# A two-block transformer kernel: merge gates by tanh at bank emptying, first branch gated on VectorE, compressed keys block-diagonal

## The chip, the cores and the metric

One core of a Trainium2 chip runs one program. The metric is the device time of an execution in microseconds, taken as the median of several runs. The engines are TensorE (PE; its weight loads are listed as PEld), VectorE (DVE), ScalarE (ACT), GpSimd (POOL) and SyncE (SP, which issues most DMAs). Products are written to eight PSUM banks of 512 float32 columns.

## What is computed

Two transformer blocks, one after the other, on 256 tokens of width 1024, in float32. Only the mixer of the first block is touched. Its lines that matter:

```
(dq, dk, dv, nq, kc_, vc_, ks_, vs_, kw_, vw_, ngate, mgate) = jnp.split(u @ w_in, split_at, axis=-1)
...
y_a = y_a.reshape(B, S, A_WIDTH) @ w_branch_a                     # differential attention, 4 heads of 128
...
k_cmp = compress(apply_rope(kv(kc_), c3, s3), cmp_pe_k, cmp_k_w1, cmp_k_w2)
o_c, o_s, o_w = nsa_attention(nq, k_cmp, v_cmp, k_sel, kv(vs_), k_win, kv(vw_))
y_b = g[:, :, 0] * o_c + g[:, :, 1] * o_s + g[:, :, 2] * o_w
y_b = y_b.reshape(B, S, B_WIDTH) @ w_branch_b
mg = jax.nn.sigmoid(mgate.astype(jnp.float32)).reshape(B, S, 2, D_MODEL).astype(u.dtype)
return (mg[:, :, 0] * y_a + mg[:, :, 1] * y_b) @ w_out
```

The scores of o_c are those of 8 query heads, in two groups of four that share a key head of 64, against 15 compressed keys per group.

## The kernel before

The 256 tokens are two tiles of 128 (index t, or q for queries), NT = 2. Every large product is made of three float32r products, high x high, low x high and high x low, accumulated in a bank (`products`, lines 470 to 472). ScalarE makes the high part of each weight unit (two rows of 128 by up to 512 columns) from the landed slab (`highs`, line 1074), VectorE the low part (`lows`, line 1700); inputs are split likewise out of the bank of a transpose (`split_high`, line 1085, `split_low`, line 1721). Four units are kept at a time: a new one is made when TensorE has used the one four before it for the second tile. Each product's name stands for its weights: kva, dq, kvb, dk, nq, dv, then mg0 to mg3 (the merge gates, four blocks of 512 columns: mg0 and mg1 for branch a, mg2 and mg3 for branch b), branch_a0 and 1, branch_b0 and 1, w_out0 and 1.

The order on each engine is written out by hand, one program per engine, and each engine runs its own queue in order. Semaphores tell when a bank is full (`full`) and emptied (`taken`). `walk` steps through a product's units on ScalarE and VectorE as `products` does on TensorE, and `advance` and `finish` place other work between the steps.

The start. The norm's inverse root `rms_x` comes from GpSimd; VectorE scales the rotation tables by it and rotates kva out of its bank, and a copy of ScalarE waits for that (line 1119).

The attention stage. 24 items (16 of them of the second attention) run beside the products mg0 to mg3 and branch_a: per item n, scores on TensorE, maximum on VectorE, exp on ScalarE, weights on VectorE, transposes on TensorE two items later, a copy on ScalarE, and values. Behind items 3 and 4 come the compressed scores (`cmp_scores`, line 708): eight matmuls per query tile, one per head, with 64 rows of the queries against the 15 keys of their group; a semaphore stands between the two groups. VectorE shifts them (`cmp_shift`). The banks of mg0 to mg3 are emptied by a ScalarE copy with the column `rms_x` as scale (line 1242), those of branch_a by a plain ScalarE copy into `xn` (line 1257).

The merge. Then ScalarE takes the sigmoid of the eight gate tiles of 128x512 in place (`merge_sigmoids`, line 1317), four before branch_b0's weight units and four between them. GpSimd multiplies branch a by its gate (line 2565), VectorE multiplies branch b, out of its bank, by its gate (line 1967) and adds both (line 1970). TensorE transposes the sum (`turn_merged`) as input of w_out. `out_added` adds w_out's bank to x (line 2008). GpSimd then opens the rows of the second block's conditioning (`ada_open`, line 2571).

Of the kernel before, what the change touches and what calls it, by code (L numbers as in the profile page):

```python
# [97 lines left out]
def build(nc, io, out):  # L98
# [40 lines left out]
    with ExitStack() as ctx:  # L139
# [9 lines left out]
        def tile(t):  # L149
            return slice(t * P, (t + 1) * P)  # L150
# [50 lines left out]
        def mb(name, shape, dtype=F32):  # L201
            return sb(name, shape, dtype, stack=mixer)
# [20 lines left out]
        kcd = mb("cmp_kT", [P, NC])  # L223
# [71 lines left out]
        x_sums, rms_x = [columns(2) for _ in range(NT)], [columns(1) for _ in range(NT)]  # L295
        sub_sums = [columns(4) for _ in range(NT)]
# [73 lines left out]
        heads_apart = sem("cmp_scores_first_half_done")  # L370
# [5 lines left out]
        pc_exp, sub_squared, sigmoids = sem("cmp_probs_exp_done"), sem("subln_squared"), sem("merge_sigmoids_done")  # L376
# [5 lines left out]
        rope_made, small_sums = sem("rope_products_made"), sem("lambda_sums_done")  # L382
        stack_made = sem("stacked_identity_made")
# [14 lines left out]
        xa_gated, ada_zero, set2 = sem("branch_a_gated"), sem("ada_zero"), sem("mixer2_constants_set")  # L398
# [25 lines left out]
        def tensor_program():  # L424
# [272 lines left out]
            def cmp_scores(q):  # L697
                key = ("cmp_scores", q)
                bank = fill_next(key, "aux")
                pe.wait_ge(keys_copied, 1)  # L700
                for t in range(NT):
                    taken(("nqT", t))
                for h in range(NSA_H):
                    rows = slice((h // HPG) * DH, (h // HPG + 1) * DH)
                    if h == HPG:
                        last.then_inc(heads_apart, 1)
                        pe.wait_ge(heads_apart, q + 1)
                    last = te.matmul(bank.ap[:, h * 16:h * 16 + NC], nqT[rows, h % HPG, tile(q)], kcd[rows, :],  # L708
                                     start=True, stop=True)
                filled(key, last)  # L710
# [353 lines left out]
        def scalar_program():  # L1064
# [156 lines left out]
            sc.activation(kcd[:, :], fills["cmp_kv"].ap[:, 0:NC], ACT.Copy).then_inc(keys_copied, 1)  # L1221
# [7 lines left out]
            def other_products():  # L1229
                for i in range(4):  # L1230
                    for n, _ in enumerate(walk(f"mg{i}", highs)):
# [4 lines left out]
                        if n % 4 == 3:  # L1236
                            key = (f"mg{i}", t)
                            full(key)
                            if i >= 2:
                                act.wait_ge(blocks_made, 8)  # L1240
                                act.wait_ge(fills["hidden", 1].emptied, fills["hidden", 1].taken)
                            sc.activation(mg[:, t, half(i)], fills[key].ap[:, :], ACT.Copy,
                                          scale=rms_x[t]).then_inc(fills[key].emptied, 1)
                        yield
                for i in range(2):
                    for n, _ in enumerate(walk(f"branch_a{i}", highs)):
                        t = n // 2
# [6 lines left out]
                        if n % 2 == 1:  # L1254
                            key = (f"branch_a{i}", t)
                            full(key)
                            sc.activation(xn[:, t, half(i)], fills[key].ap[:, :], ACT.Copy).then_inc(fills[key].emptied, 1)
# [54 lines left out]
            def merge_sigmoids(i, t):  # L1312
                for b in range(2):
                    gate = mg[:, t, half(2 * b + i)]
                    f = fills[f"mg{2 * b + i}", t]
                    act.wait_ge(f.emptied, f.taken)
                    sc.activation(gate, gate, ACT.Sigmoid).then_inc(sigmoids, 1)

            merge_sigmoids(0, 0)
            merge_sigmoids(0, 1)  # L1320
            chunk = walk("branch_b0", highs)
            advance(chunk, 3)
            merge_sigmoids(1, 0)
            advance(chunk, 1)
            merge_sigmoids(1, 1)
            finish(chunk)
# [353 lines left out]
        def vector_program():  # L1680
# [89 lines left out]
            own(last)  # L1770

# [106 lines left out]

            def other_products():
# [34 lines left out]
            def cmp_shift(q):  # L1914
                f, p_, s8 = fills["cmp_scores", q], pc[:, q, :, 0:NC], small[:, 16 + 16 * q:24 + 16 * q]
                full(("cmp_scores", q))
                sc = f.ap[:, 0:NSA_H * 16].rearrange("p (h c) -> p h c", h=NSA_H)[:, :, 0:NC]
                v.tensor_tensor(p_, sc, each(cmp_add[:, q, :]), ALU.add).then_inc(f.emptied, 1)
# [87 lines left out]
            def add_to_x(name, h, t, n_added):  # L2006
                full((f"{name}{h}", t))
                v.tensor_tensor(x[:, t, half(h)], fills[f"{name}{h}", t].ap[:, :], x[:, t, half(h)],
                                ALU.add).then_inc(x_added, 1)
                dve.wait_ge(x_added, n_added)  # L2010

            def out_added(h, t):
                add_to_x("w_out", h, t, NT * h + t + 1)
# [96 lines left out]
            def down_added(h, t):  # L2110
                add_to_x("down", h, t, 2 * NT + NT * h + t + 1)
# [354 lines left out]
        def gpsimd_program():  # L2466
# [56 lines left out]
            gp_.memset(vbd[:, :, :, :], 0.0)  # L2523
            gp_.memset(pc[:, :, :, :], 0.0).then_inc(cmp_zero, 1)
# [179 lines left out]
```

## Time and profile before

| | |
|---|---|
| runs (3) | median 768.65 us, 768.43 to 768.8 |
| the profiled execution | 767.21 us, its span 765.8 us |
| PE busy | 718.2 us (94%) |
| DVE busy | 502.5 us (66%) |
| ACT busy | 375.1 us (49%) |
| POOL busy | 89.8 us (12%) |
| mean granted clock of TensorE | 0.994 |

Times in rows are microseconds from the start of the span. In a timeline a row is a start, a duration, the engine, the line, the operation with what it writes and reads, the count, and in brackets the idle time before it with what ended it. Records of a pipelined engine overlap, so that a row of x16 is shorter than 16 durations; a float32 matmul leaves two records.

### The profile page before, as it was taken

What the parts mean: (1) busy time and instruction counts of PE and PEld (TensorE: products, weight loads), DVE (VectorE), ACT (ScalarE), POOL (GpSimd) and SP (SyncE); (2) the same over time, 40 slices, a digit from 0 to 9 for tenths busy, and PEclk for the clock granted to TensorE, in tenths of its full rate; (3) what the DMA queues carried; (4) which work ended last, traced back from release to release, by engine and by line L of the source; (5) the groups of instructions that cost most, each with busy time, mean ns of one, the idle gap of its engine ahead of it and who ended that gap; (6) DMA issues with size and microseconds to landing.
All of it is one profiled execution on the core that took longest, in us unless ns stands there. A gap on an engine that the chain in (4) does not pass through costs nothing.

```text
span 765.8 us, 9107 instructions
## 1 busy us (share of the span) xinstructions
PE 718.2 (94%) x3503; PEld 581.9 (76%) x3503; DVE 502.5 (66%) x746; ACT 375.1 (49%) x609; POOL 89.8 (12%) x119
## 2 busy tenths in 40 slices
PE   3899999999989999999999978998889999999996
PEld 3787887777867888888978757796667888888885
DVE  5765656656488787786668585766678755534634
ACT  4654546456745445344445435454535555633531
POOL 2541000200131100000000020001102212100000
PEclk9999999999999999999999999999999999999999
DMA  9868622233327697685767658463344965355411
GB/s 324 289 220 297 209 96 70 99 110 110 111 94 276 238 326 273 234 317 172 269 238 253 225 139 297 167 218 117 111 164 147 343 224 202 132 216 188 154 43 56
DMA packets 78715, 148.71 MB, mean 194 GB/s; under 512 B 3284, under 2 KB 13824, under 8 KB 78544
## 3 DMA queue, kind: packets, MB, share of 16 engines
q1 hardware_dynamic: 76464, 142.85, 53.4%
q0 software_dynamic: 1776, 4.58, 2.2%
q10 hardware_dynamic: 432, 0.70, 0.3%
q8 instruction: 28, 0.46, 0.3%
q14 instruction: 15, 0.12, 0.0%
HBM read 147.07 MB, written 1.05 MB: 193 GB/s over the span
## 4 chain that ended last, share of the span: by engine, by line
PE 75%; DVE 12%; ACT 6%; issue 4%; POOL 2%; DMA 1%; SPq 0%; DVEq 0%; ACTq 0%; POOLq 0%
PE bank L470 21%; PE bank L472 21%; PE bank L471 21%; DVE weights_low L1700 5%; PE bank L493 4%; ACT weights_high L1074 3%; PE bank L655 1%; DMA raw_weights<-in_w_in 1%; PE bank L690 1%; PE bank L764 1%; DVE uT_low L1721 1%; POOL stat L2480 1%; PE bank L657 1%; POOL merge_gates L2534 1%; PE bank L708 1%
## 5 line engine op out<-in xcount | busy, mean ns | idle before, releaser
L1700 DVE TENSOR_TENSOR weights_low<-raw_weights,weights_high 128x1024 fp32r<-128x1024 f32 (+4 forms) x222 | 259.0, 1182 | 167.0 <-ACT weights_high L1074 163.9
L1074 ACT ACTIVATE weights_high<-raw_weights 128x1024 fp32r<-128x1024 f32 (+4 forms) x222 | 224.4, 1021 | 148.6 <-PE bank L472 143.4
L470 PE MATMUL bank<-weights_high,uT_high 128*128 128x512 f32 (+4 forms) x672 | 268.1, 399 | 12.7 <-DVE weights_low L1700 6.6
L472 PE MATMUL bank<-weights_low,uT_high 128*128 128x512 f32 (+4 forms) x672 | 256.1, 381 | 0.0
L471 PE MATMUL bank<-weights_high,uT_low 128*128 128x512 f32 (+4 forms) x672 | 255.3, 380 | 0.0
L470 PEld LDWEIGHTS bank<-weights_high,uT_high 128*128 128x128 f32 x672 | 127.5, 190 | 39.6 <-DVE weights_low L1700 10.6
L472 PEld LDWEIGHTS bank<-weights_low,uT_high 128*128 128x128 f32 x672 | 127.3, 189 | 24.0
L471 PEld LDWEIGHTS bank<-weights_high,uT_low 128*128 128x128 f32 x672 | 127.6, 190 | 21.7 <-issue 2.2
L470 PE MATMUL bank<-weights_high,hidden_high 128*128 128x512 f32 x216 | 86.0, 398 | 0.4 <-DVE weights_low L1700 0.4
L472 PE MATMUL bank<-weights_low,hidden_high 128*128 128x512 f32 x216 | 86.0, 398 | 0.0
L471 PE MATMUL bank<-weights_high,hidden_low 128*128 128x512 f32 x216 | 85.2, 395 | 0.0
L1994 DVE SCALAR_TENSOR_TENSOR ada_acc<-raw_weights,c_act,ada_acc 128x512 f32<-128x512 f32 x96 | 72.2, 752 | 2.1
L471 PEld LDWEIGHTS bank<-weights_high,hidden_low 128*128 128x128 f32 x216 | 40.6, 188 | 10.6 <-issue 0.5
L470 PEld LDWEIGHTS bank<-weights_high,hidden_high 128*128 128x128 f32 x216 | 40.6, 188 | 10.5 <-issue 1.1
L472 PEld LDWEIGHTS bank<-weights_low,hidden_high 128*128 128x128 f32 x216 | 40.5, 188 | 9.4
L493 PE MATMUL bank<-constants,xn 128*128 128x128 f32 x188 | 30.1, 284 | 18.2 <-DVE xn L1735 9.4
L493 PEld LDWEIGHTS bank<-constants,xn 128*128 128x128 f32 x188 | 23.5, 145 | 26.7 <-issue 8.9
L1273 ACT ACTIVATE rows_c_d<-bank,score_negmax 128x128 f32<-128x128 f32 (+1 forms) x48 | 19.8, 416 | 34.9 <-DVE score_negmax L1897 33.0
L1344 ACT ACTIVATE bank<-x 128x512 f32<-128x512 f32 x16 | 9.6, 602 | 52.4 <-DVE x L2359 30.4
L1085 ACT ACTIVATE uT_high<-bank 128x512 fp32r<-128x512 f32 x26 | 15.3, 593 | 38.6 <-PE bank L493 38.6
L2480 POOL TENSOR_TENSOR stat<-stat,minus_half 128x1 f32<-128x1 f32 (+2 forms) x11 | 9.3, 844 | 208.6 <-DVE stat L1727 164.3
L2621 POOL TENSOR_TENSOR xn<-xn 128x512 f32<-128x512 f32 x16 | 21.9, 1367 | 74.8 <-ACT xn L1632 74.8
(256 smaller groups left out, 587.3 us busy)
## 6 DMA issues: line engine op xcount, KB each, us to landing
raw_weights<-in_w_ff SPq DMA_DIRECT2D x32, 1024.0 KB, 5.3
raw_weights<-in_w_in SPq DMA_DIRECT2D x24, 1024.0 KB, 6.3
raw_weights<-in_w_ada SPq DMA_DIRECT2D x24, 1024.0 KB, 7.4
raw_weights<-in_w_gate SPq DMA_DIRECT2D x10, 1024.0 KB, 5.5
raw_weights<-in_w_up SPq DMA_DIRECT2D x10, 1024.0 KB, 5.4
raw_weights<-in_w_down SPq DMA_DIRECT2D x10, 1024.0 KB, 5.8
raw_weights<-in_w_out SPq DMA_DIRECT2D x8, 1024.0 KB, 5.1
raw_weights<-in_w_in SPq DMA_DIRECT2D x4, 528.0 KB, 6.0
```

Source lines behind the costliest of these rows:

```text
L470: te.matmul(dst, xh, wh, start=u["opens"] and j == 0, stop=False)
L471: te.matmul(dst, xl, wh, start=False, stop=False)
L472: last = te.matmul(dst, xh, wl, start=False, stop=u["closes"] and j == u["kn"] - 1)
L493: last = te.transpose(bank.ap[0:s.shape[1], i * P:i * P + s.shape[0]], s, ident[0:s.shape[0], 0:s.shape[0]])
L1074: sc.activation(high[:, at, 0:u["kn"] * u["n"]].rearrange("p (k n) -> p k n", k=u["kn"]), W.view(u["slab"])[:, u["at"]:u["at"] + u["kn"], ...
L1085: sc.activation(dst_h, src, ACT.Copy).then_inc(input_high, 1)
L1273: last = sc.activation(e[:, c, :], s[:, c, :], ACT.Exp, bias=nmax[:, n % 4, c:c + 1], accum_out=sums4[:, n % 4, c:c + 1])
L1344: return sc.activation(f.ap[:, :], x[:, t, half(h)], ACT.Square, scale=D ** -0.5, accum_out=sums[t][:, h:h + 1])
L1700: v.tensor_tensor(l, W.view(u["slab"])[:, u["at"]:u["at"] + u["kn"], :], h.bitcast(F32), ALU.subtract).then_inc(unit_low, 1)
L1994: v.scalar_tensor_tensor(sums, W.view(slab)[:, k % 4, :], c_act[:, k:k + 1], sums, ALU.mult, ALU.add).then_inc(ada_rows, 1)
L2480: gp_.tensor_tensor(cols, cols, minus_half[:, 0:n], ALU.pow).then_inc(inverse_rms, 1)
L2621: gp_.tensor_tensor(y, y, y, ALU.mult).then_inc(squared2, 1)
```

## The change

- The merge gates. A sigmoid is half of one plus the tanh of the half. When a bank of mg0 to mg3 is emptied, ScalarE now writes the tanh of the product times half of `rms_x` instead of a copy; two small VectorE operations make the halves. The eight sigmoids are gone. The one is added where a branch is multiplied by its gate, and the factor one half is applied when w_out's bank is added to x.
- Branch a. VectorE empties its banks (`first_gated`), one plus gate times bank, into `xn`, within the steps of branch_a. ScalarE's four copies and GpSimd's four products are gone. The merge waits for neither.
- Compressed keys. `kcd` becomes block-diagonal, 128 rows by 2 x 15 columns, with zeros from GpSimd and two ScalarE copies instead of one. A query tile takes four matmuls of 128 rows by 30 columns, one per pair of heads, and the semaphore between the groups is gone; VectorE reads the scores in their new order.

```
-        kcd = mb("cmp_kT", [P, NC])
+        kcd = mb("cmp_kT", [P, G, NC])
...
-                for h in range(NSA_H):
-                    rows = slice((h // HPG) * DH, (h // HPG + 1) * DH)
-                    if h == HPG:
-                        last.then_inc(heads_apart, 1)
-                        pe.wait_ge(heads_apart, q + 1)
-                    last = te.matmul(bank.ap[:, h * 16:h * 16 + NC], nqT[rows, h % HPG, tile(q)], kcd[rows, :],
-                                     start=True, stop=True)
+                for j in range(HPG):
+                    last = te.matmul(bank.ap[:, j * CPAD:j * CPAD + G * NC], nqT[:, j, tile(q)],
+                                     kcd[:, :, :].rearrange("p g c -> p (g c)"), start=True, stop=True)
...
-            sc.activation(kcd[:, :], fills["cmp_kv"].ap[:, 0:NC], ACT.Copy).then_inc(keys_copied, 1)
+            act.wait_ge(cmp_zero, 1)
+            for g in range(G):
+                rows = slice(g * DH, (g + 1) * DH)
+                last = sc.activation(kcd[rows, g, :], fills["cmp_kv"].ap[rows, 0:NC], ACT.Copy)
+            last.then_inc(keys_copied, 1)
...
-                            sc.activation(mg[:, t, half(i)], fills[key].ap[:, :], ACT.Copy,
-                                          scale=rms_x[t]).then_inc(fills[key].emptied, 1)
+                            act.wait_ge(half_scales, t + 1)
+                            sc.activation(mg[:, t, half(i)], fills[key].ap[:, :], ACT.Tanh,
+                                          scale=half_rms_x[t]).then_inc(fills[key].emptied, 1)
...
-                        if n % 2 == 1:
-                            key = (f"branch_a{i}", t)
-                            full(key)
-                            sc.activation(xn[:, t, half(i)], fills[key].ap[:, :], ACT.Copy).then_inc(fills[key].emptied, 1)
...
-            merge_sigmoids(0, 0)
-            merge_sigmoids(0, 1)
-            chunk = walk("branch_b0", highs)
-            advance(chunk, 3)
-            merge_sigmoids(1, 0)
-            advance(chunk, 1)
-            merge_sigmoids(1, 1)
-            finish(chunk)
+            finish(walk("branch_b0", highs))
...
             own(last)
+            for t in range(NT):
+                v.tensor_scalar(half_rms_x[t], rms_x[t], 0.5, None, ALU.mult).then_inc(half_scales, 1)
...
+            def first_gated(i, t):
+
+                f = fills[f"branch_a{i}", t]
+                full((f"branch_a{i}", t))
+                taken((f"mg{i}", t))
+                v.scalar_tensor_tensor(xn[:, t, half(i)], mg[:, t, half(i)], 1.0, f.ap[:, :], ALU.add,
+                                       ALU.mult).then_inc(f.emptied, 1)
...
                         if i == 1 and n < 2:
                             split_u(("yb", n, 0), n, 4)
+                        if n % 2 == 1:
+                            first_gated(i, n // 2)
                         yield
...
-                dve.wait_ge(sigmoids, 2 * (NT * i + t + 1))
-                v.tensor_tensor(gate, f.ap[:, :], gate, ALU.mult).then_inc(f.emptied, 1)
+                taken((f"mg{2 + i}", t))
+                v.scalar_tensor_tensor(gate, gate, 1.0, f.ap[:, :], ALU.add, ALU.mult).then_inc(f.emptied, 1)
                 taken((f"branch_b{i}", t))
-                dve.wait_ge(xa_gated, NT * i + t + 1)
+                taken((f"branch_a{i}", t))
                 v.tensor_tensor(xn[:, t, half(i)], xn[:, t, half(i)], gate, ALU.add).then_inc(merged, 1)
...
+                v.scalar_tensor_tensor(x[:, t, half(h)], fills[f"w_out{h}", t].ap[:, :], 0.5, x[:, t, half(h)],
+                                       ALU.mult, ALU.add).then_inc(x_added, 1)
...
+            gp_.memset(kcd[:, :, :], 0.0)
             gp_.memset(pc[:, :, :, :], 0.0).then_inc(cmp_zero, 1)
...
-            for i in range(2):
-                for t in range(NT):
-                    pool.wait_ge(sigmoids, 2 * (NT * i + t) + 1)
-                    taken((f"branch_a{i}", t))
-                    gp_.tensor_tensor(xn[:, t, half(i)], xn[:, t, half(i)], mg[:, t, half(i)], ALU.mult).then_inc(xa_gated, 1)
```

## Rows read from the trace of the kernel before

**Rows 1.** Part 4 of the page: the chain that ended last, shares by engine:

```profile
PE 75%; DVE 12%; ACT 6%; issue 4%; POOL 2%; DMA 1%; SPq 0%; DVEq 0%; ACTq 0%; POOLq 0%
```

**Rows 2.** Windows: PE, PEld, DVE, ACT, POOL busy (instructions), granted clock, DMA share, GB/s:

```profile
100.00:110.00 10.00, 9.88 (x57) 8.49 (x57) 5.85 (x16) 4.82 (x13) 0.00 (x0) 0.88 0.00 0
...
110.00:120.00 10.00, 9.59 (x52) 7.99 (x51) 8.19 (x22) 5.01 (x14) 0.00 (x0) 0.94 0.47 145
...
210.00:220.00 10.00, 8.34 (x43) 6.65 (x42) 9.71 (x12) 6.17 (x9) 6.61 (x6) 1.00 0.30 108
...
450.00:460.00 10.00, 7.88 (x34) 6.54 (x35) 7.99 (x13) 3.36 (x6) 1.39 (x3) 0.83 0.34 121
```

**Rows 3.** Timeline of TensorE, 104 to 117 us (start, duration, engine, line, operation, idle before):

```profile
104.35 2.18 PE L708 MATMUL bank<-cmp_kT,nsa_qT 64*128 64x15 f32 x16
...
107.25 0.40 PE L470 MATMUL bank<-weights_high,uT_high 128*128 128x512 f32 x1
...
108.16 0.63 PE L470 MATMUL bank<-weights_high,uT_high 128*128 128x512 f32 x1
...
116.89 0.71 PE L686 MATMUL bank<-projected,probsT 128*128 128x128 f32 x4 [0.41 <-ACT probsT L1298]
```

**Rows 4.** Timeline of TensorE near 74 us:

```profile
74.37 0.53 PE L564 MATMUL bank<-stacked_identity,cmp_hidden_parts 128*128 128x30 f32 x4
```

**Rows 5.** Timeline of VectorE, ScalarE, TensorE, GpSimd, 18 to 40 us:

```profile
18.65 0.33 DVE L1727 TENSOR_SCALAR stat<-stat 128x1 f32<-128x1 f32 x2
...
23.88 0.28 DVE L1783 TENSOR_TENSOR rows_c_d<-bank,sin 128x128 f32<-128x128 f32 x1
...
24.51 3.89 ACT L1074 ACTIVATE weights_high<-raw_weights 128x1024 fp32r<-128x1024 f32 x4
...
26.94 0.50 PE L470 MATMUL bank<-weights_high,uT_high 128*128 128x512 f32 x1 [2.14 <-DVE weights_low L1700]
...
39.27 0.15 POOL L2525 MEMSET merge_gates<- 128x64 f32 x1
```

**Rows 6.** Groups by line and form (count | busy us, mean ns | idle before):

```profile
L1242 ACT ACTIVATE merge_gates<-bank,stat 128x512 f32<-128x512 f32 x8 | 5.5, 686 | 2.4 <-PE bank L472 2.3
...
L1317 ACT ACT_TABLE_LOAD x1 | 1.3, 1283 | 0.0
...
L1487 ACT ACT_TABLE_LOAD x1 | 1.3, 1283 | 0.0
...
L1530 ACT ACT_TABLE_LOAD x1 | 1.3, 1283 | 4.0 <-DVE gate_columns L2276 4.0
...
L2004 DVE SCALAR_TENSOR_TENSOR row_b<-bank,row_b 128x512 f32<-128x512 f32 x2 | 1.4, 685 | 0.0
```

**Rows 7.** Timeline of TensorE, ScalarE, VectorE, 197 to 206 us:

```profile
197.17 0.66 PE L493 MATMUL bank<-constants,projected 128*128 128x128 f32 x4 [0.33 <-ACT projected L1308]
...
204.30 0.58 ACT L1257 ACTIVATE xn<-bank 128x512 f32<-128x512 f32 x1
...
203.12 2.53 DVE L1700 TENSOR_TENSOR weights_low<-raw_weights,weights_high 128x1024 fp32r<-128x1024 f32 x2 [1.16 <-ACT weights_high L1074]
...
205.85 0.39 PE L470 MATMUL bank<-weights_high,uT_high 128*128 128x512 f32 x1
```

**Rows 8.** Timeline of GpSimd, VectorE, TensorE, 208 to 222 us:

```profile
209.94 4.58 POOL L2565 TENSOR_TENSOR xn<-xn,merge_gates 128x512 f32<-128x512 f32 x2 [0.48 <-ACT merge_gates L1317]
...
208.29 1.71 DVE L1970 TENSOR_TENSOR xn<-xn,merge_gates 128x512 f32<-128x512 f32 x1 [0.15 <-POOL xn L2565]
...
211.36 2.03 DVE L1700 TENSOR_TENSOR weights_low<-raw_weights,weights_high 128x1024 fp32r<-128x1024 f32 x1 [0.22 <-ACT weights_high L1074]
...
214.02 1.04 DVE L1970 TENSOR_TENSOR xn<-xn,merge_gates 128x512 f32<-128x512 f32 x1
...
215.12 0.66 PE L493 MATMUL bank<-constants,xn 128*128 128x128 f32 x4 [1.66 <-DVE xn L1970]
...
221.93 0.47 PE L470 MATMUL bank<-weights_high,uT_high 128*128 128x512 f32 x1 [1.56 <-DVE uT_low L1721]
```

More of the change, by code:

```diff
@@ L295, in build @@
         x_sums, rms_x = [columns(2) for _ in range(NT)], [columns(1) for _ in range(NT)]
+        half_rms_x = [columns(1) for _ in range(NT)]
         sub_sums = [columns(4) for _ in range(NT)]
@@ L369, in build @@
         steps, values_done = sem("product_steps_done"), sem("values_done")
-        heads_apart = sem("cmp_scores_first_half_done")
         unit_high, input_high, scalar_own = sem("unit_high_done"), sem("input_high_done"), sem("scalar_own")
@@ L375, in build @@
         keys_copied = sem("cmp_keys_copied")
-        pc_exp, sub_squared, sigmoids = sem("cmp_probs_exp_done"), sem("subln_squared"), sem("merge_sigmoids_done")
+        pc_exp, sub_squared = sem("cmp_probs_exp_done"), sem("subln_squared")
         gate_logs, head_squares = sem("gate_logs_done"), sem("head_squares_done")
@@ L382, in build @@
         rope_made, small_sums = sem("rope_products_made"), sem("lambda_sums_done")
+        half_scales = sem("half_scales_done")
         stack_made = sem("stacked_identity_made")
@@ L397, in build @@
         cmp_zero, blocks_made, ya_done = sem("cmp_zero"), sem("cmp_blocks_made"), sem("branch_a_input_done")
-        xa_gated, ada_zero, set2 = sem("branch_a_gated"), sem("ada_zero"), sem("mixer2_constants_set")
+        ada_zero, set2 = sem("ada_zero"), sem("mixer2_constants_set")
         gained2, squared2 = sem("heads_gained"), sem("relu_squared")
@@ L1246, in other_products @@
                     for n, _ in enumerate(walk(f"branch_a{i}", highs)):
-                        t = n // 2
                         if i == 0 and n == 1:
@@ L1309, in scalar_program @@
             finish(other)
[L1312 to L1317, printed above, removed]
-            merge_sigmoids(0, 0)
-            merge_sigmoids(0, 1)
-            chunk = walk("branch_b0", highs)
-            advance(chunk, 3)
-            merge_sigmoids(1, 0)
-            advance(chunk, 1)
-            merge_sigmoids(1, 1)
-            finish(chunk)
+            finish(walk("branch_b0", highs))
             def split_merged(i, t):
@@ L1916, in cmp_shift @@
                 full(("cmp_scores", q))
-                sc = f.ap[:, 0:NSA_H * 16].rearrange("p (h c) -> p h c", h=NSA_H)[:, :, 0:NC]
-                v.tensor_tensor(p_, sc, each(cmp_add[:, q, :]), ALU.add).then_inc(f.emptied, 1)
+                sc = f.ap[:, 0:HPG * CPAD].rearrange("p (j c) -> p j c", j=HPG)[:, :, 0:G * NC]
+                sc = sc.rearrange("p j (g c) -> p g j c", g=G)
+                added = cmp_add[:, q, :].unsqueeze(1).unsqueeze(1).to_broadcast([P, G, HPG, NC])
+                v.tensor_tensor(p_.rearrange("p (g j) c -> p g j c", g=G), sc, added, ALU.add).then_inc(f.emptied, 1)
                 taken(("cmp_scores", q))
@@ L2004, in ada_scale @@
                 v.scalar_tensor_tensor(row, f.ap[:, :], 1.0, row, ALU.add, ALU.mult).then_inc(f.emptied, 1)
[L2006 to L2010, printed above, removed]
             def out_added(h, t):
-                add_to_x("w_out", h, t, NT * h + t + 1)
+                full((f"w_out{h}", t))
+                v.scalar_tensor_tensor(x[:, t, half(h)], fills[f"w_out{h}", t].ap[:, :], 0.5, x[:, t, half(h)],
+                                       ALU.mult, ALU.add).then_inc(x_added, 1)
+                dve.wait_ge(x_added, NT * h + t + 1)
                 dve.wait_ge(ffn_gain_landed, 16)
@@ L2110, in down_added @@
             def down_added(h, t):
-                add_to_x("down", h, t, 2 * NT + NT * h + t + 1)
+                full((f"down{h}", t))
+                v.tensor_tensor(x[:, t, half(h)], fills[f"down{h}", t].ap[:, :], x[:, t, half(h)],
+                                ALU.add).then_inc(x_added, 1)
+                dve.wait_ge(x_added, 2 * NT + NT * h + t + 1)
                 dve.wait_ge(final_gain_landed, 16)
```

## The prediction

> **What bounds the kernel now.** I read the chain of work that ended last first: TensorE holds 75% of it, VectorE 12%, ScalarE 6% [rows 1]. So an edit is worth time where it shortens TensorE's own queue or a wait in front of it, and nothing elsewhere. Then I read windows of 10 us over the stretches that the change touches [rows 2]. From 100 to 120 us (attention items beside the merge-gate products) TensorE is busy 9.88 and 9.59 of 10 us while ScalarE is busy about half: TensorE's queue is the bound there. The granted clock is 0.88 and 0.94 in these two windows, though, and 1.00 nearly everywhere else. From 210 to 220 us (branch b, merge, the output product) TensorE is busy 8.34 and VectorE 9.71: there VectorE is the bound. Last I read the timeline of each engine in these stretches, and at the start of the kernel.
>
> **Compressed scores.** Eight heads by two query tiles are two runs of 16 matmul records on TensorE, 2.18 us each (the second one's row stands for both) [rows 3]; no other matmul overlaps them. The change has four matmuls per tile, so 8 records, and no wait between two halves. Their form (128 rows by 30 columns) is not in this place, but elsewhere: four records of 128x30 take 0.53 us [rows 4], so eight take at most 1.06; at an unchanged 2.18/16 = 0.136 us per record they take 1.09. Saved per tile 1.1 us, for two 2.2 us; bounds 2.0 (a little more per record) and 2.6 (the 0.53 us hold the tail of the last record once, so that eight take some 0.9).
>
> Just behind the second run the clock falls. At 107.25 us a product matmul still lasts 0.40 us, at 108.16 us 0.63 [rows 3]. From the windows, 0.12 x 10 + 0.06 x 10 = 1.8 us of full clock are missing [rows 2], which is some 3.6 us at the 1.2 GHz level instead of 2.4. What TensorE did before it fell is the two runs of thin matmuls, 4.4 us between them, with six product matmuls and a few short ones in the middle. The only other stretch in the trace with a lower clock from there to the end, 450 to 460 us, has TensorE at 7.88 of 10 [rows 2], behind a norm chain that let it stand; it isn't touched. With half the thin work I expect the first fall to go. Worth: 0 if it stays, 1.8 if all of the missing clock returns; I take 1.6, since transposes and short records in that stretch don't all run twice as fast.
>
> What is late next in this stretch is the item chain over ScalarE and VectorE: its one visible stall is 0.41 us, probabilities copied late [rows 3]. As ScalarE idles half of the stretch [rows 2], I let 0.3 us of the gain be lost there. Sum of the stage: -2.2 - 1.6 + 0.3 = -3.5 us, bounds -1.5 and -4.4.
>
> The two key copies on ScalarE instead of one (64 partitions by 15), and the one more free dimension in the VectorE addition of 120 elements, lie beside product matmuls that keep TensorE full; each is at most 0.2 us, and costs that if the cover is gone. What GpSimd clears for them is cleared at about 39 us [rows 5].
>
> **The start.** Halving the scales adds two 128x1 operations on VectorE ahead of the first rotation. Two such operations in a row take 0.33 us [rows 5]. They are on the path: the rotation ends at 23.88 + 0.28 = 24.16 us, a copy on ScalarE waits for it, and only behind that copy does ScalarE split the next four weight units, from 24.51; TensorE stands 2.14 us until VectorE has finished the first of these [rows 5]. So +0.3 us. GpSimd clears one more tile ahead of the block sums on which TensorE's next turn waits; 128x64 takes 0.15 us [rows 5], 30 columns about 0.1. Sum +0.4, bounds 0.1 and 0.6.
>
> **Gates by tanh.** Eight bank empties change function, not shape: 128x512 out of a bank with a column as scale, 686 ns each [rows 6]. I take the same time for tanh; it lies where the copy lay. Of ScalarE's queue the change removes the sigmoid's table load, 1.28 us [rows 6], eight sigmoids and four branch copies. There is a load at the logarithm's line and another at the next exp's [rows 6], and none at any of the copies, squares and absolute values between: a set stays until a function outside of it comes.
>
> The Trainium skill, page "ScalarE: Activation LUTs", section "Table sets: the hidden batching unit", lists tanh in the set of exp and also in the set of sigmoid, and counts exp then tanh as one load. The same section counts ln then exp as one load as well, and there the trace disagrees: the load at ln's line is followed by a load at exp's line [rows 6]. By the skill's list the sum stands as it is; if the choice of sets goes for tanh as it went for ln, the second rival below is the outcome.
>
> **Branch a out of its bank on VectorE.** Four added operations with an immediate scalar and a bank as source, at 0.685 us [rows 6], 2.7 us more in VectorE's queue between 190 and 206 us. In exchange ScalarE's queue is shorter by four copies. Its copy of the attention result, which TensorE awaits for 0.33 us at 197.17 [rows 7], comes half a microsecond earlier: -0.3.
>
> The waiting instruction is now in VectorE's queue. Three of the four find their bank full. The fourth stands behind two weight splits, which end at 203.12 + 2.53 = 205.65 us [rows 7]; it ends near 206.3. TensorE wants that bank for the second tile of branch b at 205.85, and ScalarE gives it free at 204.30 + 0.58 = 204.88 today [rows 7]. So a new stall of about 0.5 us there; queued behind it on VectorE is the first merge, which waited for the sigmoids anyway. If the splits are late, the stall grows with them.
>
> **Merge.** Today: the sigmoids, then GpSimd's products (two in 4.58 us), then VectorE's two operations. While GpSimd works, VectorE's own operations stretch: the add takes 1.71 and 1.04 us, a weight split 2.03 [rows 8], against 0.69 for an undisturbed operation on 512 columns [rows 6] and 2.53/2 = 1.27 for a split [rows 7]. That is 1.02 + 0.35 + 0.76 = 2.1 us of a queue that is the bound, and it ends in two stalls of TensorE, 1.66 us at the turn of the merged rows and 1.56 us in the output product [rows 8]. With GpSimd silent and no sigmoid to wait for, each merge is 2 x 0.69 us as soon as its bank is full. The queues laid out again: a tile of branch b is 12 matmuls at 0.23 us, 2.7 us, so the second runs from 206.1 to 208.8. ScalarE splits one unit behind its middle (207.5) and one behind its end (208.9), 0.97 us each [rows 5]; VectorE follows with 1.25 us each and is done at 211.2. The second merge then ends near 212.6, before TensorE asks for it (215.12 - 1.66 = 213.46), so the first stall goes. VectorE still owes three input splits of 0.69, two weight splits and two merges before the rows on which TensorE next waits: 7.3 us without a gap, until 219.9 at the latest, where TensorE today resumes at 221.93. The 1.56 us wait stays nearly as long, but it comes 2.0 us earlier, and a little more where the pipelined operations overlap; the 0.3 and the new 0.5 us above are contained in that. I take -2.2 for branch a and merge together; bounds -3.2 (the 1.66 and 1.56 us stalls both gone) and -0.7 (the 0.5 us stall repeats and only the stretching of one split returns).
>
> Downstream, the factor 0.5 goes into an operation of 0.685 us in place of one of 0.69: nothing. GpSimd opens the conditioning rows earlier; nobody waits for that today.
>
> **How the numbers follow.** 0.4 - 3.5 - 2.2 = -5.3 us. The profiled execution took 767.21 us (span 765.8), so 761.9; the runs shown have a median 1.4 us above it, and the same difference on 768.65 gives 763.4 us.
>
> **Rivals.** First: the clock still falls. Then the scores give only their 2.2 us, and the time is 763.4 + 1.6 = 765.0. For it: the second fall stands behind idle time, so I have one case only that ties a fall to thin matmuls. Against it: the fall follows the second run directly. Chance 0.2.
>
> Second, and slower than before: tanh and exp don't share a set, and each gate empty brings a load and exp's return another. That is 16 loads at 1.28 us, 20.5 us of ScalarE, in the items' stretch, between an exp and the copy that TensorE turns on. ScalarE is half idle there, so about half comes through: 763.4 + 10 = 773 us, up to 784 if all does. It decides from about 5.3 us, a quarter of the loads' time, on. For it: the two loads around ln. Against it: one set has served several functions everywhere else. Chance 0.1. (The list of the Trainium skill's page "ScalarE: Activation LUTs", same section, speaks against it too.)
>
> Third: the branch stage gives nothing, since VectorE's queue takes over what GpSimd and ScalarE gave up (2.7 us more in it, and a bank wait at its head). Then 763.4 + 2.2 = 765.6, and with the clock's fall staying too 767.2, within what can't be told from no change. Chance 0.1, of which 0.06 near 767.
>
> The forecast as such has 0.6, and its own range is 761.5 to 764.9. With the first and the better part of the third rival, and the best ends of the bounds (-7.5 us would be all of them at once; I go to -7.3), the range is 761.3 to 766.5. A measurement of this kernel tells 0.2% (1.5 us, so below 767.1) from no change. Faster 0.84, same 0.07, slower 0.09.
>
> **What would show it.** Right: no table load at the gates' line and none between 98 and 230 us; two runs of 8 score records of about 1.05 us; a clock of 1.00 from 100 to 120 us; no stall of TensorE at the second merged turn; weight splits of 1.22 us throughout 205 to 220 us; a stall of about half a microsecond at branch b's second tile. Wrong: loads alternating in the items, or a clock fall that only moves; VectorE waiting on a branch bank with weight splits queued behind it would break the branch sum.

## The result and the profile after

The changed kernel takes 765.26 us (median of five executions, 764.42 to 766.57), the kernel before 768.65 us in the same round: ratio 0.9956, 95% interval 0.9943 to 0.9970. Six later executions gave 765.94 us and 0.9961 (0.9946 to 0.9976). The gain is about 3.2 us where 5.3 were forecast. The profiled execution took 766.57 us, its span 765.3.

The offsets below are the start of a matmul after less the start of the same matmul before, read at matmuls on either side of a stretch. What a stretch is worth is the difference of two offsets. The offset itself is no gain or loss of the change: in this profile it stands at +1.84 us at 24.5 us already, ahead of the first instruction that the change adds (the halvings, at 25.35 us). The same matmuls are slower there in this execution (the kernel before, then the changed one):

```profile
19.78 0.34 PE L472 MATMUL bank<-weights_low,uT_high 128*128 128x384 f32 x1
19.80 0.52 PE L472 MATMUL bank<-weights_high,uT_low 128*128 128x384 f32 x1
```

It goes with the execution: e1 and e12 below, one kernel profiled twice, have +1.98 and +0.11 us at that place. The spans of the two profiles, 765.8 and 765.3 us, therefore can't be set against each other as they stand.

Part 1 of the page, busy time of each engine:

```profile
PE 718.3 (94%) x3487; PEld 581.6 (76%) x3487; DVE 504.2 (66%) x752; ACT 367.9 (48%) x597; POOL 82.7 (11%) x116
```

TensorE's busy time is that of before: it is 718.3 us in place of 718.2, though the thin score matmuls shrank. ScalarE lost 7.2 us and GpSimd 7.1; what that is worth the sums over the whole kernel can't tell.

Windows, with the columns of [rows 2]:

```profile
100.00:110.00 10.00, 10.00 (x63) 8.78 (x61) 5.50 (x15) 5.21 (x15) 0.00 (x0) 1.00 0.01 4
110.00:120.00 10.00, 8.23 (x38) 6.55 (x38) 9.27 (x24) 5.26 (x16) 0.00 (x0) 0.84 0.53 172
...
210.00:220.00 10.00, 9.55 (x48) 7.55 (x46) 9.66 (x13) 4.86 (x6) 0.00 (x0) 1.00 0.38 137
450.00:460.00 10.00, 8.57 (x37) 7.14 (x38) 8.08 (x12) 3.46 (x6) 0.70 (x2) 0.83 0.27 97
```

The clock of 0.88 that [rows 2] have at 100 to 110 us is gone, but 110 to 120 us has 0.84 in place of 0.94, and TensorE is busy only 8.23 of these 10 us. From 210 to 220 us TensorE went from 8.34 to 9.55.

Timeline of TensorE in the attention stage, answering to [rows 3]:

```profile
101.66 0.97 PE L705 MATMUL bank<-cmp_kT,nsa_qT 128*128 128x30 f32 x8
...
104.95 0.97 PE L705 MATMUL bank<-cmp_kT,nsa_qT 128*128 128x30 f32 x8
...
116.20 0.71 PE L687 MATMUL bank<-projected,probsT 128*128 128x128 f32 x4 [1.74 <-ACT probsT L1295]
116.75 1.84 PE L649 MATMUL bank<-diff_kT,diff_qT 128*128 128x256 f32 x4
...
118.88 0.78 PE L471 MATMUL bank<-weights_high,uT_high 128*128 128x512 f32 x1
...
120.28 0.39 PE L471 MATMUL bank<-weights_high,uT_high 128*128 128x512 f32 x1
```

The two runs of scores are 0.97 us in place of 2.18, and the offset falls by 1.4 at each: 2.8 us. Behind them the clock stays up, where before it fell: another 1.5 us. Then TensorE stands 1.74 us for the probabilities' copy, where it stood 0.41 [rows 3], and the offset rises by 1.5. Right behind that stall the clock falls (a 512-column matmul 0.78 us at 118.88, 0.39 at 120.28), which costs 1.6 more: the offset goes from -0.69 at 116.20 to +0.95 at 120.28.

VectorE and TensorE at the branches, answering to [rows 7, 8]:

```profile
206.20 0.68 DVE L1869 SCALAR_TENSOR_TENSOR xn<-merge_gates,bank 128x512 f32<-128x512 f32 x1
...
209.78 2.53 DVE L1683 TENSOR_TENSOR weights_low<-raw_weights,weights_high 128x1024 fp32r<-128x1024 f32 x2 [1.57 <-ACT weights_high L1071]
212.23 0.68 DVE L1964 SCALAR_TENSOR_TENSOR merge_gates<-merge_gates,bank 128x512 f32<-128x512 f32 x1
212.94 0.69 DVE L1967 TENSOR_TENSOR xn<-xn,merge_gates 128x512 f32<-128x512 f32 x1
```

```profile
206.94 0.50 PE L471 MATMUL bank<-weights_high,uT_high 128*128 128x512 f32 x1 [0.29 <-DVE xn L1869]
...
214.36 0.60 PE L494 MATMUL bank<-constants,xn 128*128 128x128 f32 x4
...
220.78 0.47 PE L471 MATMUL bank<-weights_high,uT_high 128*128 128x512 f32 x1 [1.23 <-DVE uT_low L1704]
```

The second branch's second tile waits for the gating that stands behind two weight splits: the offset rises by 0.46. The 1.66 us stall at the second merged turn is gone (-1.84), the one in the output product is 1.23 in place of 1.56 (-0.39), and the 0.33 us wait at 197 us is gone (-0.47). Together -2.24. Further on, at 272 us, 0.47 us go again: TensorE comes there 1.16 us earlier, but a weight split of ScalarE has to wait for its slab and starts at 268.85 us, where it started at 268.65. The second profile of the changed kernel (e10) loses 0.48 us there; e9, described below, comes 2.8 us earlier than the kernel before and loses nothing, so the loss isn't in every execution.

The gates' groups by line and form (count, busy us, mean ns, idle before):

```profile
L1244 ACT ACTIVATE merge_gates<-bank,stat 128x512 f32<-128x512 f32 x8 | 5.5, 686 | 2.4 <-PE bank L473 2.4
```

The tanh costs what the copy cost, 686 ns [rows 6], and the line has no table load.

### The profile page after: what moved, and what is told of

It is laid out like the page before. It is cut to its first block, busy times and chain, and to the rows that moved or that the text cites. A ratio compares the mean times of both kernels' runs of the same rounds, so it can differ in the third digit from the quotient of the medians.

```text
span 765.3 us, 9061 instructions
## 1 busy us (share of the span) xinstructions
PE 718.3 (94%) x3487; PEld 581.6 (76%) x3487; DVE 504.2 (66%) x752; ACT 367.9 (48%) x597; POOL 82.7 (11%) x116
## 4 chain that ended last, share of the span: by engine, by line
PE 73%; DVE 13%; ACT 5%; issue 3%; DMA 3%; POOL 2%; SPq 0%; DVEq 0%; ACTq 0%; POOLq 0%
PE bank L471 21%; PE bank L473 20%; PE bank L472 20%; DVE weights_low L1683 6%; PE bank L494 4%; ACT weights_high L1071 3%; PE bank L656 1%; DMA raw_weights<-in_w_in 1%; DMA raw_weights<-in_w_gate 1%; PE bank L691 1%; PE bank L761 1%; DVE uT_low L1704 1%; POOL stat L2477 1%; DVE ada_acc L1991 1%; PE bank L658 1%
```

## The experiments

Time is the median; the ratio is to the kernel before, on the same chip and in the same rounds; clock is the mean granted clock over the executions timed.

| kernel | n | us | ratio (95%) | clock |
|---|---|---|---|---|
| changed, first | 5 | 765.26 | 0.9956 (0.9943–0.9970) | 0.9932 |
| e10 changed again | 6 | 765.94 | 0.9961 (0.9946–0.9976) | 0.9917 |
| e1 keys alone | 12 | 769.38 | 1.0003 (0.9991–1.0016) | 0.9904 |
| e12 keys alone again | 12 | 768.36 | 0.9990 (0.9975–1.0005) | 0.9917 |
| e2 gates alone | 12 | 768.46 | 0.9981 (0.9961–1.0000) | 0.9913 |
| e9 scores twice | 6 | 765.60 | 0.9958 (0.9944–0.9973) | 0.9933 |
| e4 probabilities first | 11 | 769.94 | 1.0007 (0.9991–1.0023) | 0.9925 |
| e6 the same, once | 12 | 766.47 | 0.9955 (0.9939–0.9971) | 0.9916 |
| e7 GpSimd's products back | 12 | 768.30 | 0.9993 (0.9974–1.0011) | 0.9901 |
| e8 sigmoid at the bank | 9 | 772.07 | 1.0062 (1.0034–1.0090) | 0.9883 |
| e3 halvings later | 6 | 765.11 | 0.9949 (0.9933–0.9965) | 0.9927 |
| e5 gating first | 7 | 765.63 | 0.9944 (0.9922–0.9966) | 0.9923 |
| e11 three orders | 6 | 764.10 | 0.9937 (0.9922–0.9952) | 0.9945 |

The kernel before has 0.9917 over its 85 later executions. Executions of one kernel spread over 2 to 8 us, and they go with the clock: a line with one slope for all executions of all kernels has 0.57 us for each 0.001. Read at one clock by that line, the keys alone give -0.6 and -0.9 us (each +-0.6, two standard errors), the gates alone -1.6 (+-0.6), the whole change -3.0 and -3.5 (+-0.9 and 0.8). Such a reading leaves out what a change does to the clock itself.

**Keys alone, and gates alone.** e1 puts only the block-diagonal keys into the kernel before; e2 takes only them out of the changed one.

```
-        kcd = mb("cmp_kT", [P, NC])
+        kcd = mb("cmp_kT", [P, G, NC])
...
```

> The kernel before with the compressed keys' part alone (block-diagonal keys, four matmuls per query tile); gates and branches as before. Theory A: TensorE's queue gets 2.8 us shorter (1.4 per tile), of which the item chain over ScalarE takes back about 1.3 us as a stall of TensorE in front of the transposes of item 4 or 5; a clock fall stays somewhere in 105 to 121 us. Time 768.65 - 2.8 + 1.3 = about 767.1 us. Rival B: stall and moved clock fall take back all of it, 768.7 us, and the whole gain of the change is the branches'. If the clock doesn't fall at all in that stretch: about 765.5 us.

> The changed kernel with the old compressed scores (eight matmuls of 64 rows per tile, the semaphore between the groups). Theory A: the branch stage gives 2.2 us, the start costs 0.3 us: 768.65 - 1.9 = about 766.7 us, and the clock falls behind the second run of scores as in the kernel before. Rival B: 765.3 us, all of the gain.

e1 gained nothing that can be told, nearer to the rival. Its trace shows why: the runs of scores are 1.4 us shorter each, the first fall is gone, and then come the same 1.74 us stall (116.01 us) and a clock of 0.66 from 116 to 121 us. e2 keeps the old scores; its clock is 0.81 from 107 to 111 us, a fall without a stall ahead of it, as in the kernel before. Its branch stage has +0.45 and -1.83 us at the two stalls, as in the whole change. The kernel of e1, run again as e12:

> The kernel before with the block-diagonal keys alone, once more, since the first look at it had a clock fall right behind the new stall at 116 us. Theory: the stage from 99 to 122 us is 2.8 us shorter in a profile without that fall and 1.2 us shorter with it, and what becomes of it in the time hangs on the falls of the clock further on, so the ratio to the kernel before lies between 0.9965 and 1.0. Rival: the thin matmuls saved are worth nothing at all in the time, whatever the clock does, and the ratio is 1.000 to 1.0015 as first measured.

Here too the fall came behind the stall, and with it the stage is 1.1 us shorter: the offset is +1.41 ahead of the first run of scores, -1.39 at the end of the stall and +0.27 behind the fall. The ratio lies in the theory's range, but its interval reaches into the rival's. Without the line, neither part alone can be told from no change: the interval of e2 reaches 1.0000. By the line, the parts add up to some -2.4 us and the whole to -3.3, within their errors.

**Is TensorE's own time worth anything there?** e9 issues every score matmul twice, so that TensorE has its thin work back and the item chain is left as it is.

```
...
+                    for _ in range(2):
+                        last = te.matmul(bank.ap[:, j * CPAD:j * CPAD + G * NC], nqT[:, j, tile(q)],
...
```

> The changed kernel with each score matmul on the compressed keys issued twice (16 records in the two runs of the stage in place of 8 each; the result is the same). Theory: from about 102 to 116 us the end is set by the item chain on VectorE and ScalarE, which does not wait for TensorE; TensorE's second set of matmuls (0.97 us a run more, 1.9 us in all) eats the 1.74 us stall ahead of the probabilities' transposes at 116.20, which shrinks to 0.1 to 0.4 us, and the time stays within 0.5 us of the changed kernel's. By that, what the compressed keys save on TensorE can't show in the time either. Rival: TensorE's own work sets the end there, the stall stays at 1.5 us or more behind later work, and the time grows by 1.5 to 2.0 us.

The timeline of TensorE and its windows in e9:

```profile
101.04 1.87 PE L706 MATMUL bank<-cmp_kT,nsa_qT 128*128 128x30 f32 x16
...
105.22 1.86 PE L706 MATMUL bank<-cmp_kT,nsa_qT 128*128 128x30 f32 x16
...
116.24 0.71 PE L687 MATMUL bank<-projected,probsT 128*128 128x128 f32 x4 [0.86 <-ACT probsT L1296]
```

```profile
110.00:120.00 10.00, 9.14 (x52) 7.71 (x51) 9.24 (x24) 5.25 (x16) 0.00 (x0) 1.00 0.54 170
```

TensorE works 1.8 us more (1.87 and 1.86 less twice 0.97). From the last short matmul ahead of the first run of scores to the turn of the probabilities it takes 15.50 us (100.74 to 116.24), in place of 14.85 in the next profile of the changed kernel, e10 (100.87 to 115.72): 0.65 us come through, 1.1 are absorbed, and the stall is 0.86 us in place of 1.73. It did not shrink to the 0.1 to 0.4 us of the theory, since the first run still delays the item's maximum behind it, by 0.6 us (it starts 5.96 us after that short matmul, against 5.33). The time is 765.60 us beside 765.94 in the same rounds, without the rival's 1.5 to 2.0; read at one clock by the line it is 0.9 us more, within the error of 1.1. And the clock does not fall in this stretch of this profile, with as many thin records as the kernel before has: their number isn't enough to make a fall each time. Their form is not the old one, though (128 rows by 30 columns, and no wait between two halves).

The chain of waits from 100 to 116 us shows what the stage stands on. Before (start, us, what):

```profile
104.42 1.00 PE bank L708 x8
105.47 1.06 PE bank L708 x8
...
110.49 0.44 PE bank L472
111.01 1.06 ACT weights_high L1074
```

and in e10, the changed kernel, whose second profile had no fall there:

```profile
101.22 0.13 PE bank L658
101.38 0.69 DVE score_negmax L1892
...
108.72 1.05 ACT weights_high L1071
109.80 2.36 DVE weights_low L1683 x2
112.16 0.61 DVE score_negmax L1892
...
115.39 0.28 ACT probsT L1295
115.67 0.04 issue
115.72 0.71 PE bank L687 x4
```

Before, the chain runs on TensorE through both runs of scores and the fall, to 110.9 us, and then over the engines. After, it leaves TensorE at 101.38 us and comes back at 115.72: maxima, splits and exps, with the second run of scores wholly in their shadow. From the last short matmul ahead of the first run of scores (start 99.25 before, 100.87 in e10) to the turn (116.89 and 115.72) it takes 14.85 us in e10 in place of 17.64 before: -2.8 is what the stage gives where no fall follows.

> The changed kernel as it is, on the same chip as its neighbours in this job. Theory: 0.9956 of the kernel before, as first measured, within 0.0015; the mean granted clock of an execution differs from one to the next by where TensorE's clock falls, and the time goes with it. Rival: the first five executions were lucky in that, and the ratio comes out above 0.998.

The first ratio came back. The turn in e10's timeline, and its window:

```profile
115.72 0.71 PE L687 MATMUL bank<-projected,probsT 128*128 128x128 f32 x4 [1.73 <-ACT probsT L1295]
116.27 1.03 PE L649 MATMUL bank<-diff_kT,diff_qT 128*128 128x256 f32 x4
```

```profile
116.00:121.00 5.00, 5.00 (x28) 4.22 (x28) 3.88 (x14) 2.56 (x11) 0.00 (x0) 1.00 0.62 211
```

So one kernel has the fall behind its stall in one profile (0.66 from 116 to 121 us) and not in the next (1.00). Of the eight profiles of kernels with a stall of 1.73 us or more at that turn, six have the fall behind it (the changed kernel, e1, e12, e3, e5, e7; not e10 and e8); of the four with 0.2 to 0.9 us and the new scores (e4, e6, e9, e11), none. The tie to a stall is a loose one: behind the wait at 27 to 29 us, 2.08 to 2.45 us in all fourteen profiles, the clock falls in seven (0.79 from 26 to 34 us in e2, e6, e7, e8, e9, e11, e12) and stays in the other seven.

**Taking the stall away.** e4 lets ScalarE copy the probabilities ahead of the weight splits and bank empties of each item, e6 in the sixth item alone (`n == 5`).

```
+                if n == 5:
+                    probs_copy()
                 advance(other, shares[n])
...
+                if not (n == 5):
+                    probs_copy()
```

> The changed kernel with one order turned on ScalarE: in each item the copy of the transposed probabilities comes before the weight splits and the gate empties, not after them. Theory A: the 1.74 us stall of TensorE behind item 4's transposes (after the compressed scores) is ScalarE's order, a split of 1.05 and an empty of 0.68 ahead of the copy; it shrinks to about 0.4 us and the time to about 764 us. Rival C: the weight splits then come late instead, VectorE's low parts with them, and the time stays at 765.3 us or gets longer by up to 1 us per gate product.

> The changed kernel with ScalarE's order turned in item 5 alone, where the trace shows the 1.74 us stall: the copy of the probabilities before that item's weight split and gate empty. Theory A: the chain of item 5 over ScalarE is what took back the keys' gain, and the standing TensorE brings a clock fall of 1.6 us behind it. Stall 1.74 to about 0.4 us, and where the clock no longer falls there a further 1.6: 762.5 to 764.2 us. Rival C: the weight split is itself on the path; the stall comes back within two items, and the time stays at 765.3 us or is 1 us longer.

Where TensorE stands in e6 from 112 to 125 us:

```profile
114.23 0.71 PE L687 MATMUL bank<-projected,probsT 128*128 128x128 f32 x4 [0.22 <-ACT probsT L1295]
...
121.16 0.41 PE L494 MATMUL bank<-constants,cmp_probs 128*128 128x128 f32 x2 [0.87 <-ACT cmp_probsT L1286]
```

The stall at the turn is gone (-1.55) and no fall follows, but 1.0 us comes back at the next copy. In e4 the same order costs +1.3 at 137 us, +1.0 at 143, +1.4 at 193 and +0.4 at 200: elsewhere the splits and empties are what is late, and e4 loses all that the change had won. In e6 the 0.5 us that remain can't be told from the changed kernel: its median of 766.47 us is not below it, and the 762.5 to 764.2 us of its theory did not come.

**GpSimd's products back.** e7 adds four products of 128x512 on GpSimd, with an output that is overwritten, where the old ones stood.

```
+            taken(("branch_a1", 1))
+            for i in range(2):
+                for t in range(NT):
+                    gp_.tensor_tensor(ada_acc[:, i, :], x[:, t, half(i)], x[:, t, half(i)], ALU.mult).then_inc(echoed, 1)
```

> The changed kernel with four GpSimd products of the old shape (128x512) added at the place of the old ones, on a tile that nobody awaits; nothing else. Theory A: VectorE's adds and splits that lie beside them stretch again as before (an add to 1.0 to 1.7 us from 0.69, a split to about 2 us from 1.23), and as VectorE is the bound there, about 1.5 to 2.2 us of the branch gain go: 767 us. Rival D: the stretch in the kernel before came from waiting for the gated product and not from GpSimd's presence; the durations stay and the time is 765.3 us.

GpSimd and VectorE in e7:

```profile
207.90 5.59 POOL L2563 TENSOR_TENSOR ada_acc<-x 128x512 f32<-128x512 f32 x4 [62.51 <-DVE xn L1870]
```

```profile
208.45 1.03 DVE L1968 TENSOR_TENSOR xn<-xn,merge_gates 128x512 f32<-128x512 f32 x1
210.71 3.85 DVE L1684 TENSOR_TENSOR weights_low<-raw_weights,weights_high 128x1024 fp32r<-128x1024 f32 x2 [1.23 <-ACT weights_high L1072]
...
215.20 0.69 DVE L1968 TENSOR_TENSOR xn<-xn,merge_gates 128x512 f32<-128x512 f32 x1
```

An add beside GpSimd takes 1.03 us and the two splits 3.85, against 0.69 and 2.53 without: 1.66 us of VectorE, of which 1.0 reached TensorE (+0.68 at the turn, +0.33 in the output product, against the changed kernel). So silencing GpSimd is part of the branch stage's gain. The time rose by 2.4 to 3.0 us over the changed kernel's two medians. By the line above, its lower mean clock (0.990) goes with 0.9 to 1.8 us of that.

**A second table.** e8 writes a sigmoid instead of the tanh at the gates' banks, with constants 0 and 1 in place of 1 and one half; the result is the same.

```
-                            sc.activation(mg[:, t, half(i)], fills[key].ap[:, :], ACT.Tanh,
-                                          scale=half_rms_x[t]).then_inc(fills[key].emptied, 1)
+                            sc.activation(mg[:, t, half(i)], fills[key].ap[:, :], ACT.Sigmoid,
+                                          scale=rms_x[t]).then_inc(fills[key].emptied, 1)
```

> The changed kernel with the sigmoid itself at the emptying of the gates' banks, in the place of tanh (the one added and the one half become zero and one, so that every instruction keeps its shape). It prices the rival of the prediction: ScalarE loads a table at each of the eight empties and one more at the next exp, 16 loads of 1.28 us. Theory A: 20.5 us more on ScalarE, about half of it on TensorE's path, 765.3 + 10 = 775 us. Rival: all of it, 786 us; or hidden, below 768 us.

Groups by line in e8, then its chain of waits from 113 us:

```profile
L1244 ACT ACT_TABLE_LOAD x8 | 10.3, 1283 | 0.1
L1270 ACT ACT_TABLE_LOAD x8 | 10.3, 1283 | 4.5 <-DVE score_negmax L1892 4.4
```

```profile
114.31 0.94 ACT weights_high L1071
115.25 0.02 issue
115.27 1.28 ACT L1244
116.55 0.01 issue
116.56 0.33 ACT merge_gates L1244
116.89 0.25 issue
117.15 0.39 ACT probsT L1295
```

Sixteen loads, 20.5 us, and by the median 6 to 7 us more time than the changed kernel: a third comes through, in part at the copies that TensorE turns on (the stall at 117.58 is 3.16 us there). The median hides two groups: five of the nine executions took 769.9 to 772.1 us with a mean clock of 0.991 to 0.994, four took 777.1 to 777.7 with 0.982 to 0.984, which is some 12 us more than the changed kernel. The profile is of the first group; where the clock fell in the second is not shown. The gate's load stands in the chain itself. The kernel is slower than before, so the second rival was a real one, at 6 to 12 us. The Trainium skill, page "ScalarE: Activation LUTs", section "Table sets: the hidden batching unit", puts tanh into the set of exp and sigmoid into another: the changed kernel's trace agrees on the one (no load at L1244), e8's on the other (eight loads there and eight at the exps).

**Three small orders.** e3 places the two halvings ahead of the weight splits of dk, where they run at 54.27 us; e5 gates a bank ahead of the weight split in the last step of each half; e11 has both and e6's order.

```
-            for t in range(NT):
-                v.tensor_scalar(half_rms_x[t], rms_x[t], 0.5, None, ALU.mult).then_inc(half_scales, 1)
...
+                    chunk = walk(f"branch_a{i}", lows)
+                    for n in range(4):
+                        if n == 3:
+                            first_gated(i, 1)
+                        advance(chunk, 1)
...
```

> The changed kernel with the two halvings of the scales moved from ahead of the first rotation to the steps of dk. Theory A: they lie on the path of the start, so TensorE resumes its second product 0.3 us earlier: 765.26 - 0.3 = 765.0 us. Rival: the four weight splits are awaited for another reason (their slab), no change, 765.3 us. The time alone can hardly tell 0.3 us; the trace of the start can.

> The changed kernel with one order turned on VectorE: in the last step of each half of branch a the gating of the second tile out of its bank comes before the weight split, not behind it. Theory A: TensorE's stall before the second tile of branch b, 0.46 us longer than in the kernel before, goes; about 0.5 us less, 764.9 us. Rival: the splits, 0.7 us later, are awaited themselves a product later; no change, 765.3 us.

> The changed kernel with three steps reordered: the halvings of the scales behind the conditioning branch's first steps, the gating ahead of the weight split in the last step of each half of the first branch, and in the sixth item alone ScalarE's copy of the probabilities ahead of its other copies. Theory: each gives what it gave alone in the trace and they add up: 0.35 us at 29 us, 0.44 at 207, and 0.5 (1.55 at 116.2 less 1.0 taken back at 123.75), so 1.3 us less than the changed kernel. Rival: the three are lost in the stalls behind them, and the time stays within 0.4 us of the changed kernel's.

e5 gained 0.44 us at 207 us, where the 0.29 us wait is gone. e3 gained 0.26 at 29 us on the first profile of the changed kernel, but that profile was odd there:

```profile
29.07 0.50 PE L471 MATMUL bank<-weights_high,uT_high 128*128 128x512 f32 x1 [2.42 <-DVE weights_low L1683]
```

```profile
27.21 0.50 PE L471 MATMUL bank<-weights_high,uT_high 128*128 128x512 f32 x1 [2.16 <-DVE weights_low L1683]
```

(the changed kernel, then e3). That wait is 2.42 and 2.45 us in two profiles with the halvings ahead of it and 2.17 to 2.19 in seven (e10's among them); without them it is 2.08 to 2.16 in five. So the halvings cost some 0.05 us in most profiles. Neither e3 nor e5 can be told in its time. e11 can: 764.10 us beside 765.94 in the same rounds, five of its six executions below the changed kernel's lowest (764.44), the sixth at 764.55. Its ratio, 0.9937, is the best of the study. But its clock is higher by 0.0028, which by the line goes with 1.6 of the 1.8 us; that the three orders are the cause isn't shown.

## Why the prediction was right and where it was not

The time, 765.26 us, lies in the range of 761.3 to 766.5 and faster than before by over 0.2%, but 1.9 us above the 763.4 forecast. By its steps:

- **The start**, +0.4: 0.3 in the first profile of the changed kernel and in e4, some 0.05 in seven others. Too high.
- **Branch a and merge**, -2.2: -2.24. The stall at branch b's second tile came (0.46, forecast 0.5), the 1.66 us stall went, the 1.56 us one stayed nearly as long, and e2 and e7 show the same pieces alone. Right in each piece; of the 2.1 us of VectorE's stretching, e7 brings back 1.66 on VectorE and 1.0 on TensorE. The 0.47 us that go again at 272 us were not in the sum.
- **Gates by tanh**, nothing: 686 ns before and after, no load. Right. Of the rival, e8 shows what it would have cost: 6 to 7 us by the median and some 12 in four of nine executions, on either side of the 10 forecast.
- **The attention stage**, -3.5 as -2.2 - 1.6 + 0.3: this is the step that failed, in two of its three terms. The scores gave 2.8, above the bound of 2.6 (eight records 0.97 us, not 1.06 to 1.09). The fall behind them went, -1.5. But "0.3 us of the gain be lost there" to the item chain was 1.5: the stage is now 14.85 us of chain over VectorE and ScalarE, and e9 shows that of 1.8 us of TensorE's time in it only some 0.65 counts. I had read that ScalarE idles half of the stretch and took idle time for slack; the stall of 0.41 us in [rows 3] was the chain's end showing already. Of the 4.3 us that TensorE's queue became shorter, 1.5 were lost to that chain. The sum without a fall is -2.8, 0.7 short.
- **The clock**: I held that half the thin work would keep it up. The fall behind the scores is gone in all twelve profiles with the new form and there in both with the old one (the kernel before and e2), so that much came as forecast; but six of eight profiles have a fall behind the new, longer stall, at 1.6 us. That is the fall "that only moves" which the prediction named as a sign of being wrong. The mean granted clock of the timed executions is hardly higher than before (0.9932 and 0.9917 against 0.9917). With the fall the stage gives -1.1 to -1.2, near what e1 and e12 measure (-0.6 and -0.9). If it comes in three of four executions, the stage is worth 0.75 x -1.2 + 0.25 x -2.8 = -1.6, and the sum 0.1 - 1.6 - 2.2 = -3.7, or -3.2 with the 0.47 us lost at 272 us; both lie within the errors of the -3.0 and -3.5 measured. That share is an estimate from eight profiles of seven kernels, not a count over executions.

The first rival, a clock that still falls at 765.0 us, names nearly the measured time, but by another mechanism: it had the old fall stay and no longer stall. That the time fell inside the range, near this rival's figure, is luck as far as the attention stage goes.

Left open: why the fall of the kernel before comes at 107 us without a stall ahead of it, and why e10 and e8 have none behind theirs. No run has thin matmuls of the old form without their wait between the halves, or the new form with such a wait, so whether the form, the wait or the time of the two runs together (4.4 us, against 3.7 in e9) makes the old fall isn't shown.

## What to carry to other kernels

Before pricing work taken off a busy engine, follow the chain of the other engines across the same stretch from where it last left that engine: its length is the floor, and an engine that is half idle in a window can still be the chain. A small stall at the end of a stretch says that the floor is near. And where the clock falls beside a stretch that is to be shortened, count the fall as moved unless the trace shows that no longer wait is put in its place.

## What the runs showed of the hardware

- The granted clock fell to its lower level (1.2 GHz) behind a wait of 1.7 us of TensorE at 114 to 117 us in six of seven profiles, but not behind one of 3.16 us in e8, and behind one of 2.1 to 2.5 us at 27 to 29 us in seven of fourteen; its place differs from one execution of a kernel to the next (0.66 and 1.00 from 116 to 121 us). Two medians of twelve executions of one kernel, on two chips, were 769.38 and 768.36 us, with mean clocks of 0.9904 and 0.9917.
- A VectorE weight split beside GpSimd's products takes 1.9 us (3.85 for two) in place of 1.27, an add 1.03 in place of 0.69; one that reads a bank stayed at 0.68. In the kernel before, a split that started at 209.93 us, 0.01 us ahead of a product, kept 1.21 us, and the product took 2.37 us where the first took 1.29: the delay can fall on either engine, as far as the profile's rough times of GpSimd tell.
- A float32 matmul of 128 rows by 30 columns takes some 0.23 us for its two records (16 records 1.87 us), that of 64 rows by 15 columns 0.27, with one wait between two halves (16 records 2.18): a quarter of the numbers, and no less time.
